# Forgetting scores from transformed queries instead of keys, in an eight-core attention layer kernel

**Profiler page.** One profiled execution on the slowest core, in us unless ns is written; L12 is line 12 of the kernel. 1 busy time (PEld: TensorE's weight loads), 2 busy tenths in 40 slices (PEclk: granted clock), 3 DMA queues, 4 the chain that ended last, 5 costly groups with the idle time before them and its releaser, 6 DMA issues.

```text
span 521.0 us, 6071 instructions; the slowest of 8 cores (502.9 to 521.0 us)
## 1 busy us (share of the span) xinstructions
PE 485.2 (93%) x2296; PEld 327.1 (63%) x2296; DVE 288.3 (55%) x477; ACT 162.6 (31%) x269; POOL 101.9 (20%) x52
## 2 busy tenths in 40 slices
PE   4566989999999899999999999999999999999995
PEld 1454867888887686555655666666555676645541
DVE  3899699956779323114232579976466641444112
ACT  3852425462243610002011335541223220330212
POOL 0055659665566710000000000000000000000000
PEclk9977998888888788888999999999999999999998
DMA  8999999999999976899999799999999999998993
GB/s 212 327 332 330 308 321 280 266 256 293 307 305 318 319 173 185 231 319 269 306 323 301 226 301 336 332 309 326 297 333 333 313 319 287 331 331 274 301 277 114
DMA packets 47031, 151.33 MB, mean 290 GB/s; under 512 B 5477, under 2 KB 6261, under 8 KB 46492
## 3 DMA queue, kind: packets, MB, share of 16 engines
q1 hardware_dynamic: 46780, 150.68, 92.6%
q10 hardware_dynamic: 192, 0.27, 0.1%
q0 software_dynamic: 32, 0.01, 0.0%
HBM read 150.39 MB, written 0.55 MB: 290 GB/s over the span
## 4 chain that ended last, share of the span: by engine, by line
PE 74%; DVE 11%; DMA 5%; issue 4%; ACT 3%; POOL 1%; SPq 0%; DVEq 0%; ACTq 0%
PE bank L593 13%; PE bank L728 12%; PE bank L594 12%; PE bank L595 12%; DVE w_raw L1173 6%; PE bank L749 5%; PE bank L638 4%; DMA w_raw<-stream 4%; PE bank L641 3%; PE bank L644 3%; PE bank L739 3%; DVE w_lo L1119 2%; DMA x_sb<-x 2%; PE bank L868 1%; PE bank L837 1%
## 5 line engine op out<-in xcount | busy, mean ns | idle before, releaser
L932 ACT ACTIVATE w_hi<-w_raw 128x512 fp32r<-128x512 f32 (+6 forms) x91 | 72.9, 803 | 185.6 <-DMA w_raw<-stream 160.1
L1119 DVE TENSOR_TENSOR w_lo<-w_raw,w_hi 128x512 fp32r<-128x512 f32 (+2 forms) x60 | 51.8, 869 | 86.9 <-ACT w_hi L932 86.7
L1436 POOL TENSOR_TENSOR w_lo<-w_raw,w_hi 128x896 fp32r<-128x896 f32 (+5 forms) x31 | 73.1, 2363 | 65.4 <-ACT w_hi L932 65.4
L593 PE MATMUL bank<-w_hi,h_hi 128*128 128x512 f32 (+1 forms) x192 | 73.5, 383 | 0.0
L594 PE MATMUL bank<-w_lo,h_hi 128*128 128x512 f32 (+1 forms) x192 | 69.3, 361 | 0.0
L595 PE MATMUL bank<-w_hi,h_lo 128*128 128x512 f32 (+1 forms) x192 | 69.3, 361 | 0.0
L728 PE MATMUL bank<-w_raw,xo_mix 128*64 128x512 f32 (+2 forms) x288 | 67.9, 575 | 0.0
L593 PEld LDWEIGHTS bank<-w_hi,h_hi 128*128 128x128 f32 x192 | 36.8, 192 | 26.2 <-issue 17.4
L593 PE MATMUL bank<-h_hi,w_hi 128*128 128x512 f32 x112 | 47.4, 423 | 1.1 <-DVE kw L1186 0.7
L638 PE MATMUL bank<-h_hi,w_hi 128*128 128x512 f32 x112 | 35.5, 467 | 13.5 <-ACT h_hi L985 13.5
L594 PE MATMUL bank<-h_lo,w_hi 128*128 128x512 f32 x112 | 46.8, 418 | 0.0
(11 more groups left out here) (203 smaller groups left out, 609.6 us busy)
## 6 DMA issues: line engine op xcount, KB each, us to landing
w_raw<-stream SPq DMA_DIRECT2D x225, 512.0 KB, 8.4
w_raw<-stream SPq DMA_DIRECT2D x34, 256.0 KB, 7.0
w_raw<-stream SPq DMA_DIRECT2D x18, 448.0 KB, 8.9
x_sb<-x SPq DMA_DIRECT2D x4, 1024.0 KB, 12.0
w_raw<-stream SPq DMA_DIRECT2D x7, 320.0 KB, 6.1
w_raw<-stream SPq DMA_DIRECT2D x8, 274.0 KB, 5.2
w_raw<-stream SPq DMA_DIRECT2D x8, 262.0 KB, 7.1
w_raw<-stream SPq DMA_DIRECT2D x2, 384.0 KB, 7.9
```

The lines of the kernel that those rows point to most:

```text
L593: pe.matmul(dst, a_hi, b_hi, start=first, stop=False)
L932: act.activation(split(w)[0], raw(w), ACT.Copy).then_inc(hi_done, 1)
L1119: dve.tensor_tensor(lo, raw(w), hi.bitcast(F32), ALU.subtract).then_inc(lo_done, 1)
L1436: pool.tensor_tensor(lo, raw(w), hi.bitcast(F32), ALU.subtract).then_inc(pool_lo, 1)
```

**Timings so far.**

| | us |
|---|---|
| median of 3 runs | 510.51 |
| lowest, highest | 508.99, 563.54 |
| the profiled execution's span on its slowest core (core 7, granted clock 0.924) | 521.0 |
| spans of the cores of die 0 in it (clock 0.979 to 0.988) | 503.8 to 507.2 |
| TensorE busy, core 7 | 485.2 (93%) |
| VectorE busy | 288.3 (55%) |
| ScalarE busy | 162.6 (31%) |
| GpSimd busy | 101.9 (20%) |
| moved by DMA | 151.33 MB, mean 290 GB/s |

**Task.**

```python
h = _rms_norm(x, pre_norm[l]) * (1.0 + scale[:, None]) + shift[:, None]
proj = h @ w_in[l]
(u_a, gb_a, gc_a, z_a,
 q_f, k_f, v_f, f_f, z_f,
 q_n, kc_n, vc_n, ks_n, vs_n, kw_n, vw_n, g_n, z_n) = _split_columns(proj)
...
# forgetting attention, for a block i of queries
sc = jnp.einsum('bqhd,bkhd->bhqk', qi, k, preferred_element_type=jnp.float32) * scale
sc = sc + ci[..., :, None] - cum[:, :, None, :]      # cum: running sum of log_sigmoid(f_f + b_f)
sc = jnp.where(kpos[None, :] <= qpos[:, None], sc, -jnp.inf)
p = jax.nn.softmax(sc, axis=-1)
return jnp.einsum('bhqk,bkhd->bqhd', p.astype(v.dtype), v)
...
y = jnp.concatenate([y_a * jax.nn.silu(z_a), y_f * jax.nn.silu(z_f), y_n * jax.nn.silu(z_n)], axis=-1) @ w_out[l]
x = x + gate[:, None] * _rms_norm(y, post_norm[l])
```

**Modification.** The scores of a forgetting head are `q (h Wk)^T`. Before, `h Wk` was made for all six heads. Now `q Wk^T` is made for the core's 64 tokens (units "fk": the weights as they come, turned in memory, are the stationary operand), is split into a rounded part `qk_hi` and a remainder `qk_lo`, and multiplies `h` in three matmuls for each of the 16 tiles of `h`, two heads together. The four tiles made in pieces in the first stage are now forgetting values, transposed into `vals` afterwards; the panel of 512 value columns is gone. Own-token panels are reordered, with the forgetting queries earlier; the output units stand alone at the end.

```diff
-PANELS = [[(VS, KV, 0), (VW, KV, KV)], [(V_F, 512, 2 * KV)], [(V_F + 512, D_FOX - 512 + HF, 2 * KV + 512)]]
+PANELS = [[(VS, KV, 0), (VW, KV, KV)], [(V_F + 512, D_FOX - 512 + HF, 2 * KV + 512)]]
...
 OWN_PANELS = [
-    (Z_F, 512, [("z", CT + i) for i in range(4)]),
     (Z_F + 512, 512, [("z", CT + 4), ("z", CT + 5), ("qn", 0), ("qn", 1)]),
     (Q_N + 256, 512, [("qn", i) for i in range(2, 6)]),
     (G_N, GATES + 256, [("z", CT + HF), ("z", CT + HF + 1)]),
+    (Z_N + 256, 512, [("z", CT + HF + i) for i in range(2, 6)]),
+    (Q_F, 512, [("qf", i) for i in range(4)]),
+    (Q_F + 512, 256, [("qf", 4), ("qf", 5)]),
     (U_A, 512, [("u", i) for i in range(CT)]),
     (GC_A, 512, [("gc", i) for i in range(CT)]),
-    (Z_N + 256, 512, [("z", CT + HF + i) for i in range(2, 6)]),
+    (Z_F, 512, [("z", CT + i) for i in range(4)]),
     (GB_A, 512, [("gb", i) for i in range(CT)]),
     (Z_A, 512, [("z", i) for i in range(CT)]),
-    (Q_F, 512, [("qf", i) for i in range(4)]),
-    (Q_F + 512, 256, [("qf", 4), ("qf", 5)]),
 ]
+OWN_A, OWN_B = 4, 8
...
-KF_EARLY = 4
-EARLY_TILES = [("kw", 1)] + [("kf", i) for i in range(KF_EARLY)]
+VF_EARLY = 4
+EARLY_TILES = [("kw", 1)] + [("vf", i) for i in range(VF_EARLY)]
...
-GATES_TAIL, GATES_A, GATES_B = 0, 4, 26
+GATES_TAIL, GATES_A, GATES_B = 0, 8, 14
+CMP_OVER = 0.75
-OUT_ORDER = [*range(CT), *range(CT + HF, KT), *range(CT, CT + HF)]
+OUT_ORDER = [*range(CT + HF, KT), *range(CT), *range(CT, CT + HF)]
...
+    def keys(p):
+        return [("fk", (p, half, hh), HALF) for half in range(2) for hh in range(2)]
...
     units += weave(panel(0)[1:], [("cmp", (q,), 4 * CMP_HID) for q in range(16)],
-                   [u for j in range(QN_LAST + 1) for u in own(j)], gate(GATES_TAIL, GATES_A))
-    units += spread_own(weave(panel(1) + panel(2), [u for j in range(QN_LAST + 1, NOP) for u in own(j)],
-                              gate(GATES_A, GATES_B), last_over=GATES_OVER))
-    units += weave([("out", (i, half), HALF) for i in range(OUT_SPLIT) for half in range(2)],
-                   [u for i in range(KF_EARLY, HF) for u in tile("kf", i)], gate(GATES_B, 2 * KT),
-                   over=[1.0, KF_OVER, GATES_END])
+                   [u for j in range(OWN_A) for u in own(j)], gate(GATES_TAIL, GATES_A), over=[1.0, CMP_OVER, 1.0, 1.0])
+    units += spread_own(weave(panel(1), [u for j in range(OWN_A, OWN_B) for u in own(j)], gate(GATES_A, GATES_B)))
+    units += spread_own(weave([u for p in range(PAIRS) for u in keys(p)], [u for j in range(OWN_B, NOP) for u in own(j)],
+                              gate(GATES_B, 2 * KT)))
+    units += [("out", (i, half), HALF) for i in range(OUT_SPLIT) for half in range(2)]
     units += [("out", (i, half), HALF) for half in range(2) for i in range(OUT_SPLIT, KT)]
...
         if kind == "fox":
+            part = max(w + 2, FK_AT[p][0] + FK_LAG)
+            w = max(w + JOB_STEP, FK_AT[p][1] + FK_LAG)
...
+            at(part, "score_part", j)
...
-                if kind == "tile":
-                    name, i, k0, step = where
...
-                    for k in range(k0, k0 + step):
-                        cs = slice((k - k0) * P, (k - k0 + 1) * P)
-                        mm = exact(bank[4][:, :], hi[:, cs], lo[:, cs], h_hi[:, k, :], h_lo[:, k, :],
-                                   k == 0, k == KT - 1)
+                if kind == "fk":
+                    p, half, hh = where
+                    if hh == 0:
+                        if p == 0 and half == 0:
+                            pe.wait_ge(turned, TURN["own_turn", QF_LAST] + 1)
...
+                        else:
+                            pe.wait_ge(qk_lo_done, 2 * (2 * p + half))
+                    for t in range(KT // 2):
+                        cols_of = slice(t % 4 * P + hh * OWN, t % 4 * P + (hh + 1) * OWN)
+                        mm = pe.matmul(bank[2 + t // 4][:, cols_of], raw(w)[:, t * P:(t + 1) * P], qf[:, 2 * p + hh, :],
+                                       start=True, stop=True)
...
+            def vf_turn(i):
+
+                pe.wait_ge(early_out, NE)
+                for s in range(ST):
+                    mm = pe.transpose(TURNED[:, s * P:(s + 1) * P], vf_early[:, i, s * P:(s + 1) * P], ident)
+                mm.then_inc(turn_mm, 1)
...
+            def keys_score(p, half):
+
+                pe.wait_ge(qk_lo_done, 2 * (2 * p + half) + 2)
+                for k in range(half * KT // 2, (half + 1) * KT // 2):
+                    pe.matmul(SCORE[:, :], qk_hi[:, k, :], h_hi[:, k, :], start=k == 0, stop=False)
+                    pe.matmul(SCORE[:, :], qk_hi[:, k, :], h_lo[:, k, :], start=False, stop=False)
+                    pe.matmul(SCORE[:, :], qk_lo[:, k, :], h_hi[:, k, :], start=False, stop=False)
+
+            def score_part(j):
+
+                pe.wait_ge(nmx_done, j)
+                keys_score(JOBS[j][1], 0)
...
                 if kind == "fox":
-                    pe.wait_ge(turned, max(TURN["own_turn", NOP - 1], TURN["cum", 0]) + 1)
-                    if 2 * p >= KF_EARLY:
-                        pe.wait_ge(tile_done, 2 * p + 2 - KF_EARLY)
-                    for half in range(2):
-                        h = 2 * p + half
-                        pe.matmul(SCORE[half * OWN:(half + 1) * OWN, :], qf[:, h, :], keys_f(h), start=True, stop=False)
+                    keys_score(p, 1)
+                    pe.wait_ge(turned, TURN["cum", 0] + 1)
...
+                        if i >= 2 and i % 2 == 0:
+                            act.wait_ge(s_mm, JOBS.index(("fox", i // 2 - 1)) + 1)
+                        for n in range(2):
+                            act.activation(qk_hi[:, 8 * (i % 2) + 4 * n:8 * (i % 2) + 4 * n + 4, :],
+                                           bank[2 + n][:, :].rearrange("p (k q) -> p k q", k=4), ACT.Copy).then_inc(qk_hi_done, 1)
...
+                    if name == "qk_out":
+                        for n in range(2):
+                            k0 = 8 * (i % 2) + 4 * n
+                            dve.wait_ge(qk_hi_done, 2 * i + n + 1)
+                            dve.tensor_tensor(qk_lo[:, k0:k0 + 4, :], bank[2 + n][:, :].rearrange("p (k q) -> p k q", k=4),
+                                              qk_hi[:, k0:k0 + 4, :].bitcast(F32), ALU.subtract).then_inc(qk_lo_done, 1)
```

More of the change, by code:

```diff
@@ L108 @@
 AHEAD, LOOK = NSPLIT - 1, 5
-PANEL_STEP = (1, 1, 2)
+PANEL_STEP = (1, 2)
 HALF = D // 2
@@ L203, in spread_own @@
             between = units[before[-1] + 1:n] if before else units[:n]
-            if not any(u[0] == "panel" for u in between):
-                later = [u for u in range(n, len(units)) if units[u][0] == "panel"]
+            if not any(u[0] in ("panel", "fk") for u in between):
+                later = [u for u in range(n, len(units)) if units[u][0] in ("panel", "fk")]
                 if later:
@@ L237 @@
 CMP_AT = [last_of("cmp", lambda a, q=q: a[0] == q) for q in range(16)]
-KF_END = {i: last_of("tile", lambda a, i=i: a[1] == i) for i in range(KF_EARLY, HF)}
+FK_AT = [[last_of("fk", lambda a, p=p, half=half: a[:2] == (p, half)) for half in range(2)] for p in range(PAIRS)]
 POOL_W = list(range(N_FIRST))
 def is_split(kind, where):
-    return kind in ("first", "early", "tile", "panel") or kind == "own" and where[0] in (U_PANEL, GC_PANEL)
+    return kind in ("first", "early", "panel") or kind == "own" and where[0] in (U_PANEL, GC_PANEL)
 SPLIT_W = [w for w, u in enumerate(WEIGHTS) if is_split(*LOADS[u][:2])]
@@ L257 @@
 HALF_END = last_of("out", lambda a: a[1] == 0)
-CAUSAL_AFTER = WEIGHTS[OWN_END[-1]] + NRAW
+OWN3_END = max(OWN_END[U_PANEL], OWN_END[GC_PANEL])
+CAUSAL_AFTER = WEIGHTS[OWN3_END] + NRAW
 GATE_LAST = max(ADA)
 GATE_AT = min(w for w, u in enumerate(WEIGHTS) if u > GATE_LAST)
-H_END = max(w for w, u in enumerate(WEIGHTS) if LOADS[u][0] in ("panel", "tile"))
 JOBS = [(kind, p) for p in range(PAIRS) for kind in ("sel", "win", "cmp")] + [("fox", p) for p in range(PAIRS)]
@@ L300, in plan_tasks @@
         at(OWN_END[GC_PANEL] + TURN_LAG + TAKE + 1 + tap, "conv_tap", tap)
-    at(max(PANEL_END[2], OWN_END[-1]) + 1, "logf")
-    at(max(PANEL_END[2], OWN_END[-1]) + 6, "cum")
+    for i in range(VF_EARLY):
+        at(N_FIRST + 3 + 3 * i, "vf_turn", i)
+    at(max(PANEL_END[1], OWN3_END) + 1, "logf")
+    at(max(PANEL_END[1], OWN3_END) + 6, "cum")
+    for p in range(PAIRS):
+        for half in range(2):
+            at(FK_AT[p][half], "qk_out", 2 * p + half)
     at(OWN_END[ZA_PANEL] + TURN_LAG + TAKE + 4, "conv_y")
@@ L306, in plan_tasks @@
     for j, (kind, p) in enumerate(JOBS):
[L307 to L310, removed]
+        if kind == "fox":
+            assert p == 0 or w < FK_AT[p][0]
+            part = max(w + 2, FK_AT[p][0] + FK_LAG)
+            w = max(w + JOB_STEP, FK_AT[p][1] + FK_LAG)
+            assert part < w and (p > 0 or part > max(PANEL_END[1], OWN3_END) + 6)
+            at(part, "score_part", j)
         else:
             w = start + JOB_STEP * j
-            if kind == "fox":
```

(46 more changed lines are left out.)

32 lines of the change are left out of this document (12 added, 20 removed).

**After the run.** Change in run time: +3.1%.

| | us |
|---|---|
| changed kernel, median of 4 runs (range) | 525.09 (523.94 to 527.52) |
| kernel before, the two runs that enter the ratio | 508.99 and 510.51 |
| ratio, 95% interval | 1.031 (1.024 to 1.038) |
| predicted | 500.5, range 491 to 511 |
| spans of the 8 cores in the profiled execution | 518.2 to 523.2, clock 0.962 to 0.971 |

The kernel before also ran once at 519.42 and once at 563.54 us; such slower runs of either kernel enter no ratio in this document.

A forecast was written before the change was run, and what follows sets the result against it. TensorE's throughput was taken to bound the kernel from the first stage's end on. From 510.5 us, 11 less TensorE work, 7 less splitting, plus 6 for handoffs and 2 for output units gave 500.5 us, range 491 to 511.

The forecast's parts named there:

- From the end of the first stage on, TensorE's throughput bounds the kernel: From 180 us on the chain is nearly all matmuls; the stream is close behind at 310 to 337 GB/s.
- the charge for output units that stand alone: Output units at the end: 50 us of loads, of which the ring of 12 buffers hides 19; 2 us allowed.
- 11 us less work on TensorE: Matmuls on the path: 64.5 us removed, 53.5 us added by the new products and transposes, net 11 us less.
- 7 us less for the splitting: VectorE: twenty weight units no longer rounded and subtracted; of about 14 us in the chain, 7 counted as gained.
- 0.215 us for an exact matmul: Rate used for the removed matmuls, from four half-width records in 0.86 us; 144 exact score matmuls added, 31 us.
- The six handoffs of the new product: New products pass two ScalarE copies and two VectorE subtractions, partly overlapped: some 1 us lost each, 6 us.
- the strongest way to slower: Handoffs nearly in full, 3 us six times, 6 us DMA wait, no splitting gained: about 523.5 us; slower 0.08.
- the DMA wait of the output stage: Term of the slower case: the output stage waits on DMA for 6 us.

**Why the prediction was wrong.**

Four stretches of the kernel are named here: the first woven stage (about 180 to 280 us), the second (to about 373 us), the key stage (from the first to the last matmul of the new key products, 373.8 to 467.0 us on the slowest core) and the output stage (468.1 to 516.2 us). Gate units are 32 weight units of 0.5 MB that only VectorE reads. "Halved" means that half the bytes of each weight unit that TensorE reads as it comes are loaded, and the matmuls read them twice.

**The main cause: the stream of weights became the limit in two stretches, and that costs 22 to 23 us.** Halved, the changed kernel went from 525.1 to 501.9 us with the same matmuls; the kernel before, halved too, stayed at 508.8 (508.6 as it is). Of the 23.2 us, 11.6 lie ahead of the key stage and 11.6 in the output stage (48.1 to 36.5 us) on the slowest cores; the key stage took 93.2 us in both. Over the means of the eight cores it is 10.0 and 11.7 us. Halving the bytes of the output units alone brought their stage to the same 36.5 us.

**"From the end of the first stage on, TensorE's throughput bounds the kernel" held for the kernel before only.** It was read from a chain with hardly any DMA in it and then taken over for the changed order. Windows of that trace, of the kernel before (core 3), showed the DMA share at 0.96 to 1.01 from 300 to 440 us: TensorE was the limit by a small margin. The limit has to be judged stage by stage in the new order, from the bytes and the matmul time that each stage then has.

**The step that failed most is the charge for output units that stand alone: 2 us were allowed, and it measured 11.6.** The sum was 32 units of 0.5 MB at 330 GB/s, 50 us, less 19 us that the ring of 12 buffers hides. Two things were left out. The stage also loads 1 MB more (the tokens and the gate row), 3 us at that rate. And a full ring is no reserve while TensorE does something else: in a run with 12 gate units moved from the key stage to the stage ahead of it, so that the ring was full, the loads waited 7.1 us in one piece while TensorE made the last forgetting scores, the last 17 units were still used one by one as they landed, and the stage took 46.8 us. In the kernel before, the output units were woven with two key tiles, and their matmuls never waited for the stream.

**No charge was made for the first woven stage, and that term was some 6 us or more.** The change put 4 more gate units and 8 more own-token units into it. TensorE waited 5.8 us in one piece up to 270.75 us (1.6 us halved), and the matmuls behind the wait ran at half the clock. With 8 gate units moved out of this stage, and nothing else changed, the kernel took 515.9 us, 9.2 less; over the means of the eight cores 6.6 us of it lie ahead of the key stage. On the slowest cores it is 4.7 us, and most of the rest is a stretch of the key stage at the lower clock that the one core had and the other had not.

**The saving, 11 us less work on TensorE and 7 us less for the splitting, was right in sign and too large.** With both kernels halved, the changed one is 6.9 us faster, where the sum of 11 and 7 saved and 6 lost said 12. The saving by less splitting was not measured by itself. The sum took 0.215 us for an exact matmul, the rate of a half-width record, where its own row for an exact one gives 0.23; at that figure 144 fewer of them are 2 us more of saving, so this error lies the other way. Two parts of the gap are known. TensorE waited 8.1 us from 180 us on in the halved changed kernel and 3.3 us in the halved kernel before; the longest of the 8.1 is 2.2 us for the convolution's result, a wait that the kernel before does not have. And the lower clock in the key stage makes 93.2 us of it where a core without it needs 88.4.

**The six handoffs of the new product, 1 us each behind copies and subtractions of 0.8 to 0.9 us, were charged too much.** The copies took 0.60 us and the subtractions 0.69. On the changed kernel's slowest core the key matmuls waited for the remainder `qk_lo` once, 1.1 us. So the strongest way to slower that was named, handoffs of 18 us with a sum of 523.5 us, came near the measured time by luck: of its terms only the DMA wait of the output stage was real, and larger than its 6 us.

**Repairs by order alone did not hold.** Weaving 12 output units in among the last key units brought 2.3 us, which is not clear of noise: the stream then ran at its limit from 420 us to the end. Moving 12 gate units from the key stage to the stage ahead of it brought nothing (525.0 us): on the slowest core the key stage then began 6.4 us later. Emptying the first woven stage as well gave 526.6 us, with the stream at its limit at 300 to 340 us. Only the halved bytes, and the 8 gate units taken from the first woven stage, made it clearly faster. The kernel before moved 311 GB/s at 280 to 420 us, the changed one 274 on the same core: the bytes that the stream did not carry there are left for the stages behind.

The Trainium skill's page "HBM Reference", section "Specifications (TRN2)", gives about 358 GB/s for a core when both cores of its pair stream. The traces agree in order, not as a hard ceiling: from 180 us on, the windows of 20 us with a DMA share of 0.97 or more show 284 to 354 GB/s, and one shows 367 (480 to 500 us on one core, with 12 gate units moved ahead of the key stage).

**What to carry to other kernels.**

When a change removes matmul work from a kernel whose stream is nearly as busy as its TensorE (here a DMA share of 0.97 at 280 to 420 us), add up both for each stage of the new order, bytes at the measured rate and matmuls at the measured time; the saving counts only where matmuls are still the longer of the two. A last stage that is rich in bytes and poor in matmuls is a costly place, since no later work covers it (11.6 us here), and a ring of buffers hides no more than its own depth, once. Halving the bytes and leaving the matmuls is a quick way to see which of the two a kernel waits for, and where.

**What the hardware showed beside this.**

The clock fell after a wait that went back to the stream. TensorE was idle for 5.84 us to 270.75 us. It waited for ScalarE's copy of an own-token result (`staged`), and ahead of that copy ScalarE had the rounding of a weight unit that landed only at 269.67 us. The chain of core 1 of the changed kernel, and then the windows around with the granted clock:

```profile
257.93 11.74 DMA w_raw<-stream
...
270.23 0.39 ACT staged L1077
270.75 1.98 PE bank L737 x4
272.73 3.61 PE bank L781 x16
```

```profile
264.00:272.00 8.00, 2.16 (x14) 0.61 (x8) 2.33 (x3) 2.50 (x5) 0.00 (x0) 0.76 1.01 335
272.00:278.00 6.00, 6.00 (x23) 4.96 (x22) 0.94 (x4) 0.94 (x2) 0.00 (x0) 0.50 0.73 258
```

0.50 is the level of 1.2 GHz; the 16 records of L781 took 3.61 us there, and the same 16 took 1.73 us at full clock in the kernel before. The Trainium skill's page "TensorE: Matmul & The Clock Gate", section "What's actually happening", describes a gate set by how busy the engine was lately; the trace agrees with that for this wait.

A shorter idle time did not always have that effect. Core 1 was idle 2.17 us before 380.14 us and then ran at 0.54 of the full clock from 380 to 390 us; core 7 was idle 2.20 us before the same instruction at 379.95 us and kept the full clock. All eight cores had this wait of 2.2 us, for the convolution's result on VectorE; on four the clock fell (0, 1, 2 and 5), on four it did not. So 4.8 us of the key stage (93.2 instead of 88.4) are there on one core and not on the other, and a single core's trace can't tell what such a gap will cost.
